# Gate and up in whole 128-column weight blocks, and a loop on TensorE, for the first layer's experts

**Trace summary.** One profiled execution on the slowest core, in us unless ns is written; L12 is line 12 of the kernel. 1 busy time (PEld: TensorE's weight loads), 2 busy tenths in 40 slices (PEclk: granted clock), 3 DMA queues, 4 the chain that ended last, 5 costly groups with the idle time before them and its releaser, 6 DMA issues.

```text
span 3608.9 us, 71927 instructions
## 1 busy us (share of the span) xinstructions
PE 3372.9 (93%) x30572; PEld 2302.5 (64%) x30572; DVE 1174.2 (33%) x2567; ACT 707.2 (20%) x1346; POOL 116.6 (3%) x191
## 2 busy tenths in 40 slices
PE   7899999999999899999999989899999999999998
PEld 4456757678764776777677656667677564444544
DVE  1443415346625111111111453425274332222222
ACT  3313321122322000000001432320132201111111
POOL 0000100000000000000000000100000000000000
PEclk9999999999999999999999999999999999999999
DMA  5511120021035899999999401120212269999996
GB/s 226 227 47 59 34 82 13 30 71 46 14 128 220 344 358 352 356 366 373 353 364 365 167 12 62 52 82 13 87 39 76 109 267 416 416 417 419 416 414 289
DMA packets 101983, 738.34 MB, mean 205 GB/s; under 512 B 8272, under 2 KB 14672, under 8 KB 59744
## 3 DMA queue, kind: packets, MB, share of 16 engines
q1 hardware_dynamic: 90512, 692.54, 48.7%
q0 software_dynamic: 11216, 42.00, 4.0%
HBM read 710.34 MB, written 18.92 MB: 202 GB/s over the span
## 4 chain that ended last, share of the span: by engine, by line
PE 73%; DMA 14%; DVE 7%; issue 3%; ACT 3%; DVEq 0%; POOL 0%; SPq 0%; ACTq 0%; POOLq 0%
PE psum L664 14%; PE psum L1265 9%; PE psum L1256 8%; DMA ring<-in_w_e_gate 8%; PE psum L554 8%; PE psum L547 5%; PE psum L1297 5%; PE psum L1117 4%; PE psum L666 3%; DMA ring<-in_w_ada 2%; PE psum L1303 2%; DMA ring<-in_w_e_down 2%; PE psum L531 2%; PE psum L1313 2%; DVE work L2013 2%
## 5 line engine op out<-in xcount | busy, mean ns | idle before, releaser
L664 PE MATMUL psum<-HT,ring 128*128 128x256 f32 x2560 | 599.7, 388 | 13.4 <-DVEq L2266 5.3
L664 PEld LDWEIGHTS psum<-HT,ring 128*128 128x128 f32 x2560 | 488.0, 194 | 98.1 <-issue 21.6
L1265 PE MATMUL psum<-work,ring 128*64 128x96 f32 x11264 | 485.9, 247 | 43.4 <-issue 32.2
L1265 PEld LDWEIGHTS psum<-work,ring 128*64 128x64 f32 x11264 | 471.5, 137 | 59.9 <-issue 49.5
L1496 ACT ACTIVATE work<-psum,small 128x768 f32<-128x768 f32 (+4 forms) x208 | 146.1, 703 | 696.7 <-PE psum L1303 325.6
L554 PE MATMUL psum<-ring,HT 128*128 128x512 f32 (+1 forms) x768 | 276.0, 521 | 0.0
L1256 PE MATMUL psum<-ring,work 128*64 128x256 f32 x1024 | 243.9, 393 | 29.1 <-DMA ring<-in_w_e_gate 28.2
L1257 PE MATMUL psum<-ring,work 128*64 128x256 f32 (+1 forms) x1024 | 238.0, 372 | 0.0
L1499 ACT ACTIVATE work<-psum 128x256 f32<-128x256 f32 (+7 forms) x219 | 103.5, 473 | 652.8 <-PE psum L554 237.8
L1297 PE MATMUL psum<-ring,work 128*64 128x512 f32 x960 | 220.3, 598 | 9.9 <-DMA ring<-in_w_e_down 9.9
L554 PEld LDWEIGHTS psum<-ring,HT 128*128 128x128 f32 x768 | 145.8, 190 | 127.3 <-issue 120.5
(11 more groups left out here) (243 smaller groups left out, 3805.9 us busy)
## 6 DMA issues: line engine op xcount, KB each, us to landing
ring<-in_w_e_gate SPq DMA_DIRECT2D x64, 2048.0 KB, 11.8
ring<-in_w_e_up SPq DMA_DIRECT2D x48, 2048.0 KB, 12.7
ring<-in_w_e_down SPq DMA_DIRECT2D x48, 2048.0 KB, 10.6
ring<-in_w_ada SPq DMA_DIRECT2D x24, 2048.0 KB, 12.4
ring<-in_w_e_up SPq DMA_DIRECT2D x32, 1536.0 KB, 10.2
ring<-in_w_gate SPq DMA_DIRECT2D x16, 2048.0 KB, 8.1
HT<-in_w_e_up SPq DMA_DIRECT2D x16, 2048.0 KB, 23.0
ring<-in_w_e_gate SPq DMA_DIRECT2D x16, 1536.0 KB
```

What stands on the lines that cost most here:

```text
L664: pe.matmul(b[:, 0:256], w[:, k, d4 * P:(d4 + 1) * P], HT[:, k, off:off + 256], start=(k == 0), stop=(k == KD - 1))
L1265: ins = pe.matmul(b[lo:lo + 64, f * cap:(f + 1) * cap], w[:, k, c0:c0 + 64], e_xs[:, k, 0:cap], start=(k == 0), stop=(k == KD - 1))
```

**Starting point.**

| what | value |
| --- | --- |
| time, median of three runs | 3610.44 us |
| span of the profiled execution | 3608.9 us |
| TensorE matmul busy over the span | 3372.9 us (93%) |
| TensorE weight load busy | 2302.5 us (64%) |
| VectorE, ScalarE, GpSimd busy | 1174.2, 707.2, 116.6 us |
| gate and up of the first layer (L1265) | from 1193.3 to 1982.6 us |
| share of the last chain: L1265 | 9% |
| weights' bandwidth, first layer's experts | 344 to 373 GB/s in full slices |
| weights' bandwidth, second layer's experts | 414 to 419 GB/s in full slices |
| instruction queue (q8) | 209 packets, 3.42 MB |

**Task.**

```python
N_EXPERTS = 16; EC_CAPACITY = 2; EXPERT_FF = 1408    # D_MODEL = 1024, SEQ = 512, CTX_LEN = 256, float32
def ec_moe(h, w_router, w_e_gate, w_e_up, w_e_down):
    ...
    cap = EC_CAPACITY * t // N_EXPERTS               # 64 of the 512 latent tokens, 32 of the 256 of the context
    ...
    xs = jax.vmap(lambda hb, ib: hb[ib])(h, idx)
    hid = jax.nn.silu(jnp.einsum('becd,edf->becf', xs, w_e_gate)) * jnp.einsum('becd,edf->becf', xs, w_e_up)
    ys = jnp.einsum('becf,efd->becd', hid, w_e_down) * vals[..., None].astype(h.dtype)
    return jax.vmap(lambda yb, ib: jnp.zeros((t, d), yb.dtype).at[ib.reshape(-1)].add(yb.reshape(-1, d)))(ys, idx)
```

**Patch.** Gate and up of the first layer take all 128 columns of a block as one stationary operand, in one call in place of two. TensorE's program for the first fifteen experts of the first layer becomes a loop on the engine, as in the second, with the semaphore counts that go up in each turn given per turn.

```diff
                                 for k in range(KD):
-                                    for half in range(2):
-                                        lo, c0 = 64 * half, f * P + 64 * half
-                                        ins = pe.matmul(b[lo:lo + 64, f * cap:(f + 1) * cap], w[:, k, c0:c0 + 64], e_xs[:, k, 0:cap],
-                                                        start=(k == 0), stop=(k == KD - 1))
+                                    ins = pe.matmul(b[:, f * cap:(f + 1) * cap], w[:, k, f * P:(f + 1) * P], e_xs[:, k, 0:cap],
+                                                    start=(k == 0), stop=(k == KD - 1))
...
-                per = {"xs": 1, "sel": 1, "idx_next": 1, "rows_in": 16, "ys_a": 1, "hid_f": 3, "hid": 3, "f_free": 4, "sel_kept": 1}
-                if two:
-                    with pe.Fori(0, NE - 1) as e:
-                        c.begin(e, per)
-                        expert(e, False)
-                        c.e = None
-                    c.finish_loop(NE - 1)
-                else:
-                    for e in range(NE - 1):
-                        expert(e, False)
+                per = {"xs": 1, "sel": 1, "idx_next": 1, "rows_in": 16, "ys_a": 1, "hid_f": 3}
+                per |= {"hid": 3, "f_free": 4, "sel_kept": 1} if two else {"ys_d": 1}
+                with pe.Fori(0, NE - 1) as e:
+                    c.begin(e, per)
+                    expert(e, False)
+                    c.e = None
+                c.finish_loop(NE - 1)
                 expert(NE - 1, True)
```

**Outcome.** The kernel now needs 2.7% more time.

| what | before | after |
| --- | --- | --- |
| time, median | 3608.89 us | 3709.14 us |
| ratio to before, 95% interval | | 1.0266 [1.0243, 1.0289] |
| span of the profiled execution | 3608.9 us | 3701.9 us |
| first layer's experts, start of gate and up to the end of down | 806.0 us | 902.5 us |
| the rest of the span behind them | 1609.6 us | 1607.6 us |

The kernel is 2.7% slower, about 100 us; between the two profiled executions the difference is 93.0 us. It lies in the first layer's experts (+96.5 us), and what comes before and behind them takes 3.5 us less. The busy time of each engine in a stretch shows it: here are the kernel before and then the kernel after, the experts' stretch and the rest behind it (length, busy us of TensorE, of its weight loads, of VectorE, ScalarE and GpSimd, then the granted clock, the share of the transfers, and GB/s).

What follows compares the result with a forecast made beforehand. TensorE was taken to bound the first layer's experts, with weight transfers close behind. Terms -24 - 32 + 30 = -26 us, about 10 us lost to weight waits, left about -15 us: 3595 us, 8 in 10 between 3565 and 3632 us.

Steps and rivals of the forecast that it cites:

- I take 82 ns: First layer's gate and up matmuls: each whole 128-column block takes 82 ns, 5632 x 82 = 462 us, 24 us less.
- The way in which it would end slower: Whole block at 90 ns adds 21 us, turns 30, only 32 of issue goes: +19 us, 3629 us; slower, chance 0.20.
- the 32 us of issue waits: TensorE's waits for instructions before first-layer gate and up vanish, as half the instructions serve the same time: -32 us.
- Fifteen turns at 2.0 us add 30 us: First layer's new loop: each turn costs TensorE 2.0 us, read from second-layer waits before gate as the jump back: +30 us.
- transfers would take back 10 us of a gain: First layer's weight transfers, nearly as slow as TensorE, turn about 10 us of the 26 us gain into waits for weights.

**Why the prediction was wrong.**

A gain of about 15 us was forecast, with 3595 us; the kernel takes 3709.14 us, 2.7% more. The main cause is the whole 128-column block: its weight load, 112 ns from one to the next, sets the pace of the matmuls, and not its streaming of 82 ns. A gap here is the time from one record's start to the next's. Point by point:

- **"I take 82 ns" for a block, and with it -24 us, is the step that failed.** The prediction took the gap of a block from a transpose with the same number of weight and moving columns. Streaming 96 columns does take 82 ns: two calls on the same 64 weight columns follow each other after 82 to 83 ns. But a record can't follow the last before its own weights are in, and 128 columns take 112 ns. Against the 86 ns that a pair of 64-column halves took on average before, that is 5632 x (112 - 86) = +146 us, and +151 us measured (636.5 against 485.9). The gap stays 112 ns when only 64 columns move, and falls to 85 ns when only 96 weight columns are loaded. With the blocks alone, and no loop, the kernel takes 3707.12 us: they are the whole loss. Two adjoining 64-column halves take 83 ns together because they lie on different columns of the array and overlap; with all eight steps of one half ahead of those of the other, neighbours on the same columns follow after 82 to 83 ns, and the loop with halves goes from 3739.90 to 3993.57 us.
- **The row that the 82 ns came from was of another kind.** It was a transpose, and its weight load, although of 128 columns, is a shorter one. The trace of before showed it. In its groups by form (1190 to 1990 us, the two last ones over the whole span), the mean ns of one stands behind the busy time:

```profile
L1224 PEld LDWEIGHTS psum<-const,X 96*128 96x128 f32 x123 | 10.8, 141 | 2.1 <-issue 0.3
...
L1166 PE MATMUL psum<-work,const 128*128 128x128 f32 x32 | 3.9, 277 | 0.0
L1166 PEld LDWEIGHTS psum<-work,const 128*128 128x128 f32 x32 | 3.7, 192 | 0.1
...
L580 PEld LDWEIGHTS psum<-const,X 128*128 128x128 f32 x48 | 5.4, 141 | 4.8 <-DVEq L2053 4.5
L917 PEld LDWEIGHTS psum<-work 64*128 64x128 f32 x60 | 8.8, 184 | 0.0
```

  The load in the transpose takes 141 ns, that of a matmul's 128-column block 192, as in the kernel after. It goes with the transpose and not with its 96 rows: a transpose of 128 rows (L580) loads in 141 ns too, and a matmul's block of 64 rows (L917) in 184. Nor is it the width of the result that costs, for the transpose writes the same 128 x 96 values as the block, at 82 to 83 ns. The matmul's kind also had its gap on show: in L1166, with 128 columns moving, the starts are 111 to 112 ns apart but for two breaks. Streaming 128 columns would take about 82.5 x 128/96 = 110 ns by estimate, so that row can't tell the load from the streaming, and no row of before had a load of 192 ns with fewer than 128 moving columns. The Trainium skill, TensorE: Matmul & The Clock Gate, LDWEIGHTS (loading the stationary operand), puts a load at the number of its columns over 1.2, in ns, which makes 107 for 128 and 80 for 96 by estimate. The measured gaps of 112 and 85 ns at full clock lie 5 ns above it; at a granted clock of 0.51 the gap with 128 weight columns was 213 ns.
- **The way in which it would end slower named the right term at too small a size.** It had the block at 90 ns, for which it gave no reason but the transpose's merged row, and 3629 us. The block takes 112 ns, for its weight load.
- **That the 32 us of issue waits (TensorE waiting for its own instructions) go was right.** None is left in front of gate and up after, nor with the blocks alone and the program written out (1.4 us idle in all). Half the instructions did it, in more time than before and not in the same, as the prediction had it; the loop wasn't needed.
- **"Fifteen turns at 2.0 us add 30 us" was wrong in its source and in its size.** The price came from a 2.0 us wait ahead of an expert's first gate matmul in the second layer's loop, read as the jump back. The trace of before settles that it is a wait for the gate weights. There is none ahead of the second expert, behind the first jump, and one of 2.10 us ahead of the last expert, which stands outside the loop:

```profile
2951.29 1.46 PE L1297 MATMUL psum<-work 128*64 128x512 f32 x6
2952.58 0.38 PE L1256 MATMUL psum<-ring,work 128*64 128x256 f32 x1
...
3542.06 0.40 PE L1256 MATMUL psum<-ring,work 128*64 128x256 f32 x1 [2.10 <-DMA ring<-in_w_e_gate]
```

  Each of the fourteen waits ends 0.04 to 0.13 us after the gate piece has landed, and no instruction packet comes in during any; only 4 come in over all those experts. As to the size: fifteen turns have fourteen jumps back, and in this kernel TensorE isn't idle at any. With the loop alone, over 64-column halves, each jump stops it twice, for 5.1 and then 5.5 us in the turn looked at and 144.9 us over the fourteen, and the kernel takes 3739.90 us. What differs is whether the body is fetched anew: 9 instruction packets over the stretch against 140, with exactly one during each of the 28 standstills.
- **That transfers would take back 10 us of a gain didn't arise.** They were close behind TensorE before, at 360 GB/s. With TensorE slower they fall to 320, and the waits for weights ahead of gate and up go from 10.2 us to 0.5.

The sum as it came out, on TensorE over the first layer's experts: +148.1 us busy, -51.6 us idle, +96.5 us; the rest of the profiled execution took 3.5 us less.

**What to carry to other kernels.**

Price a float32 matmul of short moving width by the longer of its weight load and its streaming, and take both from rows of the same kind of instruction: a transpose's load (141 ns by its record) is not a weight block's (192 ns). Where fewer columns move than are loaded, two neighbouring calls on 64 columns each can beat one on 128, since their loads and streams overlap (83 against 112 ns with 96 columns moving); order them so that neighbours lie on different columns. A loop on the engine cost nothing here where its body wasn't fetched again, and some 10 us a turn where it was; the instruction queue's packets over the stretch tell which. Before a wait is put down to a loop's jump, see whether it stands at every jump and only there.

**What the runs showed of the hardware.**

- The gap between records was 112 ns with 128 weight columns, whether 64 or 96 columns moved, and 85 ns with 96 weight columns and 96 moving. One load took 137, 165 and 192 ns for 64, 96 and 128 columns by its record, and 141 ns for 128 columns in a transpose, but a new one began every 85 and 112 ns, so successive loads overlap in part.
- Overlap between calls goes by the columns of the array: adjoining 64-column halves start 6 and 76 ns apart in turn, calls on the same 64 columns 82 to 83 ns. The Trainium skill, TensorEngine Tiling (Array Packing), Key Properties, says that different tiles can load and multiply in parallel; that is what these gaps show.
- With only 64 columns moving per 128-column load, the granted clock fell from 1.00 to 0.51 (2.4 to 1.2 GHz) at 1377.5 us, though the records show TensorE busy without a pause from 1361 us on, and came back at 1428.7 us, while down ran; the gap went from 112 to 213 ns and the kernel to 4019.64 us in its one execution. With 96 columns moving it stayed at 1.00 through the experts. A busy TensorE is thus not sure of its full clock.
- A jump back in a loop whose body was fetched anew cost 10.3 us of standstill on average over fourteen (5.1 and 5.5 us in the one shown, with the transfers' share at 0.89), with one instruction packet of 16.4 KB in each standstill; the granted clock, 0.50 in the standstill, was 0.74 over the 10 us behind it.
